# Issuing the experts' result stores from ScalarE's queue instead of GpSimd's

### What is the reference?

```python
x = x + g2 * hierarchical_moe(h, ...)      # at the end of each of the two blocks

def expert_block(args):                    # in hierarchical_moe, one expert e on its tokens xb
    xb, e = args
    return (jax.nn.silu(xb @ w_gate[e]) * (xb @ w_up[e])) @ w_down[e]

yr = lax.map(expert_block, (xr, block_e))
out = jax.ops.segment_sum(yr * row_w[:, None], row_tok, num_segments=T)   # 2 rows for each token
```

### What does the change do?

Who issues the stores.

The function that waits for a block's result and issues its store moves from GpSimd's program to ScalarE's. ScalarE issues the store of block b-1 behind the Silu of block b, and the last one of each part of the stage behind the last Silu. The transfer, its source, its destination, its semaphores and their counts stay.

```diff
@@ scalar_experts, segment
                 S.wait_ge(s["v_h"].sem, P.b0 + b)
             n = 8 * row.rows
             S.activation(v.sg[:, 0:n], k.ps[64:128, b % 2, 0:n], ACT.Silu).then_inc(*s["a_sg"].up())
+            if b > first:
+                rows_out(b - 1)
+        rows_out(end - 1)
+
+    def rows_out(b):
+        S.wait_ge(s["v_yb"].sem, P.b0 + b + 1)
+        row, u = P.blocks[b], out_buffer(P, b)
+        S.dma_start(k.YE[32 * row.at:32 * row.at + row.rows, :].rearrange("t (h n) -> h t n", h=128 // row.rows),
+                    v.yb[u][:, 0:8 * row.rows]).then_inc(*s[f"d_ys{u}"].up(16))
@@ gpsimd_experts
-    def rows_out(b):
-        G.wait_ge(s["v_yb"].sem, P.b0 + b + 1)
-        row, u = P.blocks[b], out_buffer(P, b)
-        G.dma_start(k.YE[32 * row.at:32 * row.at + row.rows, :].rearrange("t (h n) -> h t n", h=128 // row.rows),
-                    v.yb[u][:, 0:8 * row.rows]).then_inc(*s[f"d_ys{u}"].up(16))
-
@@ gpsimd_experts, segment
                 rows_in(t + XBUF)
-            if b > first:
-                rows_out(b - 1)
-        rows_out(end - 1)
```

### What does the profiler show before the change?

One profiled execution on the slowest core, in us unless ns is written; L12 is line 12 of the kernel. 1 busy time (PEld: TensorE's weight loads), 2 busy tenths in 40 slices (PEclk: granted clock), 3 DMA queues, 4 the chain that ended last, 5 costly groups with the idle time before them and its releaser, 6 DMA issues.

```text
span 3078.8 us, 34999 instructions
## 1 busy us (share of the span) xinstructions
PE 2720.5 (88%) x13368; PEld 1317.0 (43%) x13368; DVE 1137.1 (37%) x2863; ACT 654.4 (21%) x1621; POOL 304.4 (10%) x395
## 2 busy tenths in 40 slices
PE   3999999999958999999779999999999389989972
PEld 2456944444533343333334444555545234334421
DVE  5223927364352222212160002777743512222214
ACT  3214710000211111110050002556532111111111
POOL 1000000000001111101110000222400111111102
PEclk9999999999968999999989999999999599999986
DMA  7221014545039999999861000000000599999997
GB/s 284 109 76 55 2 55 164 177 142 175 34 143 342 389 354 333 390 373 359 305 227 62 28 28 1 28 28 27 16 31 33 203 371 376 372 368 346 375 389 291
DMA packets 197709, 605.18 MB, mean 197 GB/s; under 512 B 56992, under 2 KB 99496, under 8 KB 148264
## 3 DMA queue, kind: packets, MB, share of 16 engines
q1 hardware_dynamic: 140952, 531.32, 45.9%
q0 software_dynamic: 56592, 71.62, 7.2%
HBM read 554.58 MB, written 47.98 MB: 196 GB/s over the span
## 4 chain that ended last, share of the span: by engine, by line
PE 74%; DMA 12%; DVE 10%; issue 2%; ACT 2%; SPq 1%; POOL 0%; DVEq 0%; POOLq 0%; ACTq 0%
PE ps L1804 16%; DMA R<-in_w_up 9%; PE ps L1766 7%; PE ps L979 7%; PE ps L2323 7%; PE ps L2320 4%; PE ps L473 4%; PE ps L1215 3%; PE ps L983 3%; PE ps L2786 2%; PE ps L479 2%; PE ps L2564 2%; PE ps L2568 1%; PE ps L1737 1%; PE ps L785 1%
## 5 line engine op out<-in xcount | busy, mean ns | idle before, releaser
L1804 PE MATMUL ps<-R 128*64 128x512 f32 (+1 forms) x3872 | 651.7, 533 | 66.2 <-DMA R<-in_w_up 60.2
L1804 PEld LDWEIGHTS ps<-R 128*64 128x64 f32 (+1 forms) x3872 | 214.6, 130 | 422.4 <-issue 382.2
L1766 PE MATMUL ps<-R 128*64 128x512 f32 (+1 forms) x1936 | 309.8, 509 | 1.8 <-DVE R L1628 1.8
L979 PE MATMUL ps<-R 128*128 128x512 f32 x512 | 225.5, 599 | 5.6 <-DMA R<-in_w_in 5.1
L2323 PE MATMUL ps<-R 128*128 128x512 f32 x512 | 220.5, 592 | 1.6 <-DVE R L2145 1.6
L1691 ACT ACTIVATE R<-ps,small 128x64 f32<-128x64 f32 (+1 forms) x256 | 87.3, 421 | 603.7 <-PE ps L1737 603.7
L1766 PEld LDWEIGHTS ps<-R 128*64 128x64 f32 (+1 forms) x1936 | 107.1, 126 | 189.0 <-issue 172.3
L1656 DVE TENSOR_TENSOR R<-ps,R 64x512 f32<-64x512 f32 (+1 forms) x97 | 59.8, 617 | 332.1 <-PE ps L1804 211.8
L1628 DVE COPY R<-ps 128x256 f32<-128x256 f32 (+1 forms) x97 | 38.0, 392 | 341.3 <-PE ps L1748 341.3
L979 PEld LDWEIGHTS ps<-R 128*128 128x128 f32 x512 | 97.6, 192 | 129.4 <-issue 122.8
L1705 ACT ACTIVATE R<-ps 64x512 f32<-64x512 f32 (+1 forms) x97 | 52.5, 541 | 463.5 <-PE ps L1804 463.5
(11 more groups left out here) (326 smaller groups left out, 3528.5 us busy)
## 6 DMA issues: line engine op xcount, KB each, us to landing
R<-in_w_gate SPq DMA_DIRECT2D x128, 1024.0 KB, 19.0
R<-in_w_up SPq DMA_DIRECT2D x128, 1024.0 KB, 21.5
R<-in_w_down SPq DMA_DIRECT2D x128, 1024.0 KB, 22.4
R<-in_w_ada SPq DMA_DIRECT2D x40, 1024.0 KB, 5.4
R<-in_w_in SPq DMA_DIRECT2D x13, 2048.0 KB, 13.3
YE<-R POOLq DMA_DIRECT2D x42, 256.0 KB, 19.4
R<-in_w_ada SPq DMA_DIRECT2D x4, 2048.0 KB, 15.5
XR<-in_x SPq DMA_DIRECT2D x16, 512.0 KB, 10.7
```

Of the source, the lines that this page charges most:

```text
L979: i_ = T.matmul(o, wv[:, kk, cols], k.hT[:, kk, tk], start=kk == 0, stop=kk == 7)
L1766: i_ = T.matmul(k.ps[r * j:r * j + r, 5 + b % 2, 0:n], v.hT[b % 2][:, c:c + r], w[:, kk % 2, n * j:n * j + n], start=kk == 0, stop=kk == 3)
L1804: i_ = T.matmul(hidden_out(k.ps[P0 + r * j:P0 + r * j + r, b % 2, 0:n], r), x_, hidden_columns(w, r, j), start=kk == 0, stop=kk == 7)
```

### What were the times without the change?

| what | value |
|---|---|
| median of 3 runs | 3078.66 us |
| profiled execution, span from first to last instruction | 3078.8 us (the page gives no other time of it; the three timed runs took 3078.64, 3078.66 and 3082.62 us) |
| mean granted TensorE clock | 0.948 |
| TensorE busy | 2720.5 us (88%) |
| VectorE busy | 1137.1 us (37%) |
| ScalarE busy | 654.4 us (21%) |
| GpSimd busy | 304.4 us (10%) |
| stores into YE in the experts' stages | 99: 75 of 256 KB and 24 of 128 KB; 97 of them by line 1838, 2 in the loops |

### Did it help?

The edit cost 7.6% of the run time.

| | before | after |
|---|---|---|
| median | 3078.65 us (4 runs, 3077.14 to 3082.62) | 3312.22 us (4 runs, 3310.17 to 3313.91) |
| ratio, 95% interval | 1 | 1.0756 (1.0742 to 1.077) |
| span of the profiled execution | 3078.8 us | 3308.9 us |
| mean granted TensorE clock | 0.948 | 0.917 |
| first gather of the results, first stage | 1531.61 us | 1649.60 us |

The kernel became 233.6 us slower. The gathers behind the two stages place the loss: 118.0 us by the end of the first, 231.1 by the end of the second, so 113.1 between them. Behind the second stage's first gather 41.9 us are left, 42.8 before. The loss lies in the experts' stages, half in each.

What follows compares the result with a forecast made beforehand. The prediction took TensorE and the transfers, both nearly full, to bound the experts' stages. From 3078.7 us it took 2 for cheaper stores and 2 for the stages' ends, giving 3074.7 us, range 3063 to 3084.

Steps and rivals of the forecast that it cites:

- TensorE and the transfers bound the stages, and TensorE's long waits end at late weights.: Experts' stages: TensorE busy 94.37 of 100 us, DMA share 1.02; late weights cost 36.0 us in 11 second-stage waits.
- The bytes stay, the kind of queue changes.: Result stores, about 22 MB: same bytes, moved from the software queue (0.101% per MB) to the hardware queue (0.086%).
- Who issues the stores doesn't matter, since GpSimd and ScalarE each are busy only 12.5 us in 100.: Second stage: the issuing engine by itself doesn't change the time; each block's result is ready before ScalarE has other work.
- The hardware queue is cheaper, by 2 us.: Stores in both experts' stages: cheaper MB on the hardware queue save 2 us, taken from at most 10.
- the 10 us that the prediction worked out: The 97 stores: 0.3% of the span saved by the queues' price difference, if the transfers alone set the pace.
- The last store lands sooner, 2 us in all.: End of each experts' stage, where everything waits for the last store: ScalarE's issue saves 1 us per stage.
- The strongest way to the other side: a third queue takes its share and the weights come late, 3095 us.: Experts' starts: waits of 36.0 us grow by a quarter in both stages, costing 18 us; slower by over 0.2%: 0.18.

### Why was the prediction wrong?

The main cause: the moved stores ran on 2 or 4 of the 16 DMA engines, because on ScalarE's hardware queue a transfer whose outermost dimension is 2 or 4 is divided over that many. The queue's packets show it (12658, which is 97 stores of 128 and 2 or 4 closing packets each). With the same stores still issued by ScalarE, but written so that the outermost dimension is 64 or 32 rows, the queue showed 16288 packets, 16 closing ones for each transfer, and the kernel took 3037.0 us instead of 3312.2. Each result then goes out in two or four smaller transfers; smaller transfers with the outermost dimension left at 2 or 4 made the kernel slower, 3396.9 us, so the size isn't what helped.

Why few engines are too slow: they take turns between the stores' packets and the weights'. In 6.5 us of a held issue the DMA share was 12.8%, as much as two engines of 16, and the two queues had 37 packets each. In the trace's records a weight packet there (8 KB) takes 0.31 us and a store packet (2 KB) 0.08, so each of the two engines spends some three quarters of its time on the weights and one quarter on the stores. Over the whole of that held issue, 27.42 us, the stores' queue has 153 packets. That is 5.6 in a us, by which I estimate 23 us for the 130 packets of a 64-row store, where the kernel before issued the stores of such blocks 11.1 and 12.0 us apart (at 2602.08, 2613.15 and 2625.10 us). As results come faster than they drain, the issuing instruction is held, 0.52 us at best and 37.67 at worst.

The Trainium skill, "DMA: Bandwidth & Descriptors", section "Why a DMA increments its semaphore by 16 and not by 1", states the rule: the number of engines is the largest up to 16 that divides the slowest dimension of both sides. By that rule a destination of `[2, 64, 512]` gets two, and the trace agrees with its 2 closing packets for each such store. "Perfetto Trace Analysis", section "DMA Instruction — HWDGE (DVE, Sync)", says that such an instruction is recorded until all its descriptors have been generated and the sequencer is free again, and that a DMA engine can begin earlier if more are generated than fit in the descriptor buffer. Holds of up to 37.67 us would fit a buffer that stays full; that it was full, no run here shows.

The steps of the prediction, one by one:

- *TensorE and the transfers bound the stages, and TensorE's long waits end at late weights.* Right for the kernel before (60.2 us of such waits). After the change these were 41.6 us, and 126.5 us behind the late Silu and 68.8 behind ScalarE's late half of the turned rows took their place.
- *"The bytes stay, the kind of queue changes."* This is the step that failed. The bytes stayed (22.28 MB), but the number of DMA engines that carry them depends on the transfer's shape and came out as 2 or 4. I priced MB on each queue from totals in which the hardware queue's transfers were mostly the experts' weights, 384 loads of 1 MB, and carried that price to a store of another shape.
- *Who issues the stores doesn't matter, since GpSimd and ScalarE each are busy only 12.5 us in 100.* Wrong. A held issue isn't counted as busy, and held issues add up to 643 us. GpSimd's instruction for the same store took 0.7 to 0.87 us even though the stores landed after 18.9 us at the median. Yet this isn't the whole loss: with the Silu left out and the turned rows all VectorE's, the kernel with ScalarE's stores took 3301.5 us against 3083.7 with GpSimd's. There VectorE waited 365.9 us for result buffers instead.
- *The hardware queue is cheaper, by 2 us.* With the stores split in both kernels, ScalarE's queue gave 3037.0 us and GpSimd's 3030.3, with overlapping ratios. A gain of the queue was not shown. The stores did get cheaper, by more than the 10 us that the prediction worked out: the software queue's 7.2% of 3078.8 us (222 us of the 16 engines' time) became 4.2% of 3308.9 and 1.8% for the new queue (199 together). So the dearer MB were mostly the stores', not the gathers' as the prediction thought possible. But the split stores on GpSimd's queue got there too (6.5% of 3027.6 us, 197), and time on all 16 engines says nothing of two that are full.
- *The last store lands sooner, 2 us in all.* It landed later. VectorE finished the second stage's last result at about 3258 us and the first gather started at 3267.03, some 9 us, where it was 5.9 before. With ScalarE's split stores it was 5.2 us. The size was plausible for an evenly divided store, and small in any case.
- *The strongest way to the other side: a third queue takes its share and the weights come late, 3095 us.* Right in its sign, wrong in its mechanism and some fourteen times too small (16 us for 233.6). Waits for weights didn't grow. The estimate also took 36.0 us for each stage, where both together had 60.2.

The range of 3063 to 3084 us had no room for any of this. It was built from the sizes of the terms that I had thought of.

### What carries over to other kernels?

Before moving a transfer to a hardware queue, read the outermost dimension of both its sides as written: a `rearrange` that puts a 2 in front turned one 256 KB store into work for two DMA engines (a 4, a 128 KB store into work for four), and without it the same stores from the same engine were 275 us faster here. The closing packets in a hardware queue's count (here 2 or 4 for each store, or 16) show how many engines a transfer got. On GpSimd's software queue they don't tell: the same stores had 16 each there (3248 packets of 4 bytes on that queue before, 1696 with the 97 stores gone). A queue that drains more slowly than it is fed holds its issuing engine and its buffers, so ask for the time that a transfer takes to drain against the time between transfers, here about 23 us against 12, and not for the engine's busy share.

### What did the runs show of the hardware?

The stores as written cost time on GpSimd's queue as well, which I had not suspected from the kernel before. Splitting them by columns, with nothing else changed, brought 3078.0 us to 3030.3 and their median landing from 18.9 us to 5.5. Whether the shape or the smaller size does it there was not tried. The software queue's packets fell from 56592 to 24672 for nearly the same bytes. Most of the difference are packets of 8 bytes in the trace's records, 33600 before and 896 with the split; why the queue made them stays open.

An issuing instruction on the hardware queue is not a fixed cost: 0.52 us at best and up to 37.67 us for the same stores, and never over 2.31 us once they ran on 16 engines. On a DMA engine that two hardware queues shared, they took turns packet by packet, though the packets differed in size (in 6.5 us 37 of the stores' with 2 KB, and 33 of the weights' with 8 KB and 4 closing ones). And twice the packets for the same bytes on the same few engines cost 85 us more (3396.9 for 3312.2), so twice the packets made nothing like twice the loss; why not stays open.
